# A decoder block's convolution columns: weight blocks as the stationary operand, tokens moving

### What does this kernel compute?

```python
def _causal_conv(x, w):
    c = x.shape[-1]
    return lax.conv_general_dilated(
        x, w[:, None, :].astype(x.dtype), window_strides=(1,),
        padding=((GDN_CONV - 1, 0),), dimension_numbers=("NWC", "WIO", "NWC"),
        feature_group_count=c)

def reference(x, ...):
    h = _rmsnorm(x, ln1_w[l])
    proj = jnp.einsum("bsd,de->bse", h, w_in[l])
    gdn_qkv, gdn_z, gdn_a, gdn_b, swa_qkv, gate_a, gate_b = _split_cols(proj)
    ...
    # in _gdn_branch:
    qkv = jax.nn.silu(_causal_conv(qkv, conv_w))
```

### What was edited?

Six groups use a new function, `turned_group`: the weight blocks of 128 columns are the stationary operand and the 256 tokens move. Channels then stand in the rows of the accumulators. The turns, the `stage` tile, ScalarE's two reads and its copy to `xc` are gone; VectorE reads each bank into `xc`, times a row of the tokens' norm factors that a third small transfer spreads over all partitions. The convolution's four steps begin one step earlier. The core of the diff:

```diff
@@ -168,6 +167,7 @@
         qc = sb("qc", [P, NG, TT * P], F32, 196.25)
         sc = sb("sc", [P, 4 * P], F32, 199.25)
         pt = sb("pt", [P, 4 * P], F32, 202.25)
+        rstd1_row = sb("rstd1_row", [P, TT * P], F32, 201.25)
 
         gates = sb("gates", [P, 2, 4, TT, N], F32, 144)
         o_a = sb("o_a", [P, TT, HG, P], F32, 206.5)
...
@@ -536,6 +536,7 @@
                 pool.dma_start(r_rows.rearrange("(t p) -> p t", p=P), rstd1).then_inc(ev["r_moved"], 16)
                 pool.wait_ge(ev["r_moved"], 16)
                 pool.dma_start(rstd1_swa, r_rows.rearrange("(p r) -> p r", r=TT)).then_inc(ev["r_moved"], 16)
+                pool.dma_start(rstd1_row[:], r_rows.partition_broadcast(P)).then_inc(ev["r_moved"], 16)
 
             pool.wait_ge(ev["w_pt"], 2 * HS)
             pool.wait_ge(ev["w_pv"], 2 * HS)
...
@@ -639,6 +640,32 @@
                                 steps[place // 2]()
                             place += 1
 
+            def turned_group(q, g, after):
+
+                place = 0
+                for pair in range(4):
+                    for t in range(TT):
+                        for m in (2 * pair, 2 * pair + 1):
+                            if t == 0:
+                                pe.wait_ge(lo_ready, 8 * q + m + 1)
+                            if m == 0:
+                                pe.wait_ge(acc_free, 2 * g + 1 + t)
+                            for kk in range(2):
+                                for b in range(2):
+                                    at = P * (2 * t + b)
+                                    for a, (w, v) in enumerate(((hi, st_hi), (lo, st_hi), (hi, st_lo))):
+                                        last = pe.matmul(acc[:, t, TT * P * b:TT * P * b + TT * P],
+                                                         w[:, m % PIECES, kk, at:at + P], v[:, 2 * m + kk, :],
+                                                         start=m == 0 and kk == 0 and b == 0 and a == 0,
+                                                         stop=m == 7 and kk == 1 and b == 1 and a == 2)
+                            if t == 1:
+                                last.then_inc(piece_used, 1)
+                            elif m == 7:
+                                last.then_inc(acc0_done, 1)
+                            if place % 2 and place // 2 in after:
+                                after[place // 2]()
+                            place += 1
+
             def turn(src, dst, done):
 
                 for b in range(4):
...
@@ -728,22 +755,12 @@
                           tokens=one_parity if g >= 6 else None)
 
 
-            def b_turn(n):
-                def step():
-                    pe.wait_ge(acc_free, 2 * (GB_ + n) + 4)
-
-                    if n == 0:
+            def b_ss(n):
+                def step():
+                    if n:
+                        pe.wait_ge(ev["b_nl"], n)
+                    else:
                         pe.wait_ge(ev["a_stored"], 6)
-                    elif n == 1:
-                        pe.wait_ge(ev["b_xc"], 1)
-                    elif n <= 5:
-                        pe.wait_ge(ev["b_nl"], n - 1)
-                    turn(lambda t, b: stage[:, t, P * b:P * b + P], tbv, ev["b_turned"])
-                return step
-
-            def b_ss(n):
-                def step():
-                    pe.wait_ge(ev["b_xc"], n + 2)
                     pe.wait_ge(ev["b_sqlo"], n + 1)
                     for a in range(2):
                         for part in (sq_hi, sq_lo):
...
@@ -828,11 +845,12 @@
                     after[2] = ab_back
                 if gi == 1:
                     after[7] = g_sums
-                if 1 <= gi <= 6:
-                    after[1] = b_turn(gi - 1)
                 if 2 <= gi <= 5:
                     after[6] = b_ss(gi - 2)
-                group(QB + gi, GB_ + gi, 8, st_hi, st_lo, after=after)
+                if gi < 6:
+                    turned_group(QB + gi, GB_ + gi, after)
+                else:
+                    group(QB + gi, GB_ + gi, 8, st_hi, st_lo, after=after)
 
 
             W = [wk[:, 2 + n, :] for n in range(4)]
...
@@ -1253,14 +1271,6 @@
                 def step():
                     for a in steps:
                         a()
-                return step
-
-            def b_xc(n):
-                def step():
-                    if n:
-                        act.wait_ge(ev["b_conv"], 16 * n)
-                    act.wait_ge(ev["pad_made"], 1)
-                    f(xc[:, :, CONV - 1:CONV - 1 + TT * P], tbv, ACT.Copy, (ev["b_turned"], n + 1), ev["b_xc"])
                 return step
 
             def b_sigmoid(n):
...
@@ -1320,8 +1330,6 @@
                 if gi >= 2:
                     steps[0] += [b_sigmoid(n - 1)]
                 steps[2] += [w_exp(h, t)]
-                if 1 <= gi <= 6:
-                    steps[2] += [b_xc(n)]
                 if 2 <= gi <= 5:
                     steps[3] += [b_square(n - 1)]
                     steps[7] += [b_norm(n - 1)]
...
@@ -1335,11 +1343,9 @@
                 if t and gi < 7:
                     steps[6] += [w_load(h + 1)]
                 steps = {m: both(*a) for m, a in steps.items() if a}
-                if gi < 6:
-                    dst, before = lambda t: stage[:, t], (ev["b_turned"], gi) if gi else None
-                else:
-                    dst, before = lambda t, a=4 * (gi - 6): zs[:, t, a:a + 4, :].rearrange("p h d -> p (h d)"), None
-                ahead(QB + gi, 8, steps, read_out=read_out(QB + gi, GB_ + gi, 8, dst, before=before))
+                z_read = () if gi < 6 else read_out(QB + gi, GB_ + gi, 8, lambda t, a=4 * (gi - 6):
+                                                    zs[:, t, a:a + 4, :].rearrange("p h d -> p (h d)"))
+                ahead(QB + gi, 8, steps, read_out=z_read)
 
             def gate(g, cnt, which, i):
 
...
@@ -1770,13 +1775,34 @@
                         (ev["w_pv"], n + 1), ev["w_o"])
                 return step
 
+            def conv_rows(gi):
+
+                def read(t):
+                    tt_(xc[:, 2 * t:2 * t + 2, CONV - 1:CONV - 1 + TT * P],
+                        acc[:, t].rearrange("p (b n) -> p b n", n=TT * P), bcast(rstd1_row[:], 1, [P, 2, TT * P]),
+                        ALU.mult, None, acc_free)
+
+                def first():
+                    if gi:
+                        dve.wait_ge(ev["b_conv"], 16 * gi)
+                    else:
+                        dve.wait_ge(ev["pad_made"], 1)
+                        dve.wait_ge(ev["r_moved"], 48)
+                    dve.wait_ge(acc0_done, GB_ + gi + 1)
+                    read(0)
+
+                def second():
+                    dve.wait_ge(piece_used, 8 * (QB + gi) + 8 + PIECES)
+                    read(1)
+                return first, second
+
             def b_conv(n, j):
 
                 y, e = y2[n % 2], e2[n % 2]
 
                 def step():
                     if j == 0:
-                        dve.wait_ge(ev["b_xc"], n + 1)
+                        dve.wait_ge(acc_free, 2 * (GB_ + n) + 4)
                         if n >= 2:
                             dve.wait_ge(ev["b_out"], n - 1)
                     for b in range(4):
...
@@ -1895,7 +1921,7 @@
                     steps[2] += [b_silu(n - 1)]
                 if 1 <= gi <= 6:
                     for j in range(CONV):
-                        steps[3 + j] += [b_conv(n, j)]
+                        steps[2 + j] += [b_conv(n, j)]
                 if gi == 7:
                     steps[3] += [z_clamp(6)]
                     steps[5] += [z_out(6)]
...
@@ -1909,7 +1935,8 @@
                 if 3 <= gi <= 6:
                     steps[1] += [b_scaled(n - 2)]
                 steps = {m: both(*a) for m, a in steps.items() if a}
-                ahead(QB + gi, 8, steps, more_steps=lambda m, gi=gi: stored_sums(8 * (QB + gi) + m))
+                ahead(QB + gi, 8, steps, read_out=conv_rows(gi) if gi < 6 else (),
+                      more_steps=lambda m, gi=gi: stored_sums(8 * (QB + gi) + m))
 
             def gate(q, g, which, i):
                 gt = gates[:, which, bass.ds(i, 1)].rearrange("p o t n -> p (o t) n")
...
```

More of the change, by code:

```diff
@@ L98 @@
     x_square sincos table ab_hi ab_split a_sq a_ss a_ln a_rs a_t2 a_t12 a_newton a_roped a_turned a_stored
-    ab_padded ab_products ab_copied g_exps b_turned b_xc b_conv b_clamp b_sig b_silu b_sq b_sqhi b_sqlo b_ss b_nl b_rn b_out b_z w_q
+    ab_padded ab_products ab_copied g_exps  b_conv b_clamp b_sig b_silu b_sq b_sqhi b_sqlo b_ss b_nl b_rn b_out b_z w_q
     w_scores w_masked w_nm w_exp w_pturned w_pt w_pv w_rs w_o n_load n_cols n_kv n_rows n_rk
@@ L159, in build_block @@
         rope_s = sb("rope_s", [P, 2, TT, P], F32, 198)
-        stage = sb("stage", [P, TT, N], F32, 180)
         xc = sb("xc", [P, HS, TT * P + CONV], F32, 184)
@@ L728, in _ @@
                           tokens=one_parity if g >= 6 else None)
-            def b_turn(n):
-                def step():
```

(19 more changed lines are left out.)

### What does the profiler show before the change?

One profiled execution on the slowest core, in us unless ns is written; L12 is line 12 of the kernel. 1 busy time (PEld: TensorE's weight loads), 2 busy tenths in 40 slices (PEclk: granted clock), 3 DMA queues, 4 the chain that ended last, 5 costly groups with the idle time before them and its releaser, 6 DMA issues.

```text
span 1502.7 us, 19550 instructions
## 1 busy us (share of the span) xinstructions
PE 1495.5 (100%) x7458; PEld 1259.1 (84%) x7458; DVE 1142.9 (76%) x1362; ACT 810.6 (54%) x917; POOL 129.1 (9%) x169
## 2 busy tenths in 40 slices
PE   9999999999999999999999999999999999999999
PEld 7888888888888888888888888888888888888887
DVE  6877756878777877776766777778989566578978
ACT  6555444676664544544444545456656445465654
POOL 6000000000041100100000112110000111110000
PEclk9999999999999999999999999999999999999999
DMA  8878897745545444445799888766877666666874
GB/s 292 216 256 296 301 342 265 236 160 168 171 166 165 144 140 148 145 154 197 264 322 324 272 285 297 249 224 218 302 263 266 193 188 194 193 219 217 306 290 146
DMA packets 156889, 345.37 MB, mean 230 GB/s; under 512 B 8336, under 2 KB 8848, under 8 KB 153488
## 3 DMA queue, kind: packets, MB, share of 16 engines
q1 hardware_dynamic: 148960, 317.09, 62.8%
q0 software_dynamic: 6592, 25.17, 4.7%
q10 hardware_dynamic: 1264, 2.13, 0.4%
HBM read 317.11 MB, written 27.26 MB: 229 GB/s over the span
## 4 chain that ended last, share of the span: by engine, by line
PE 90%; DVE 5%; DMA 3%; ACT 1%; issue 1%; SPq 0%; POOL 0%; ACTq 0%; DVEq 0%; POOLq 0%
PE banks L630 44%; PE banks L1007 16%; PE banks L1053 9%; PE banks L1010 8%; PE banks L1075 5%; DVE lo L2188 3%; DMA raw<-in_w_ff 2%; PE banks L646 1%; DVE t_sums L2219 1%; DMA early_sum<-in_w_ff 1%; PE banks L904 1%; PE banks L913 1%; PE banks L764 0%; PE banks L653 0%; PE banks L788 0%
## 5 line engine op out<-in xcount | busy, mean ns | idle before, releaser
L1569 DVE TENSOR_TENSOR lo<-raw,hi 128x1024 fp32r<-128x1024 f32 x383 | 471.6, 1236 | 254.4 <-ACT hi L1108 252.8
L1108 ACT ACTIVATE hi<-raw 128x1024 fp32r<-128x1024 f32 x383 | 404.6, 1059 | 437.8 <-PE banks L630 258.8
L630 PE MATMUL banks<-hi,st 128*128 128x512 f32 x1584 | 499.7, 397 | 0.1
L630 PEld LDWEIGHTS banks<-hi,st 128*128 128x128 f32 x1584 | 290.7, 189 | 54.8 <-DVE lo L1569 0.5
L1007 PE MATMUL banks<-st,hi 128*128 128x512 f32 x1024 | 321.6, 395 | 0.0
L630 PE MATMUL banks<-lo,st 128*128 128x512 f32 x792 | 309.6, 391 | 0.0
L1010 PEld LDWEIGHTS banks<-st,lo 128*128 128x128 f32 x1024 | 192.4, 188 | 45.4
L1519 ACT ACTIVATE hi<-raw 128x1024 fp32r<-128x1024 f32 x160 | 169.0, 1061 | 110.6 <-PE banks L1075 61.4
L2188 DVE TENSOR_TENSOR lo<-raw,hi 128x1024 fp32r<-128x1024 f32 x160 | 192.9, 1222 | 21.0 <-ACT hi L1519 15.2
L1010 PE MATMUL banks<-st,lo 128*128 128x256 f32 x1024 | 201.2, 278 | 0.0
L630 PEld LDWEIGHTS banks<-lo,st 128*128 128x128 f32 x792 | 149.4, 189 | 31.5
(11 more groups left out here) (312 smaller groups left out, 1646.6 us busy)
## 6 DMA issues: line engine op xcount, KB each, us to landing
raw<-in_w_ff SPq DMA_DIRECT2D x116, 1024.0 KB, 5.9
raw<-in_w_in SPq DMA_DIRECT2D x99, 1024.0 KB, 5.1
raw<-w_sums SPq DMA_DIRECT2D x24, 1024.0 KB, 5.1
raw<-in_w_out SPq DMA_DIRECT2D x16, 1024.0 KB, 7.4
early_sum<-in_w_ff SPq DMA_DIRECT2D x12, 1024.0 KB, 8.0
w_sums<-early_sum SPq DMA_DIRECT2D x12, 1024.0 KB, 9.4
late_sum<-in_w_ff POOLq DMA_DIRECT2D x12, 1024.0 KB, 5.9
w_sums<-late_sum POOLq DMA_DIRECT2D x12, 1024.0 KB, 5.5
```

The lines of the kernel that those rows point to most:

```text
L630: last = pe.matmul(acc[:, t], x_t, v[:, (i + more) % PIECES, kk, :], start=m == 0 and kk == 0 and a == 0, stop=m == n - 1 and kk == 1 and ...
L1108: act.activation(hi[:, (i + more) % PIECES], raw[:, i // 2 % RAW, 2 * (i % 2):2 * (i % 2) + 2, :], ACT.Copy)\
L1569: dve.tensor_tensor(lo[:, (i + more) % PIECES], raw[:, i // 2 % RAW, 2 * (i % 2):2 * (i % 2) + 2, :], hi[:, (i + more) % PIECES].bitcast(F ...
```

### What were the times without the change?

| what | value |
|---|---|
| median of 3 runs | 1504.73 us (1503.73 to 1505.4) |
| the profiled execution's own time | 1504.53 us |
| its span in the profile | 1502.7 us |
| TensorE (PE) busy | 1495.5 us, 100% |
| weight loads (PEld) busy | 1259.1 us, 84% |
| VectorE (DVE) busy | 1142.9 us, 76% |
| ScalarE (ACT) busy | 810.6 us, 54% |
| chain that ended last, PE's share | 90% |
| chain that ended last, DVE's share | 5% |
| mean granted TensorE clock | 0.999 |

### What was expected?

TensorE was taken to bound the stretch; 1504.7 + 3.6 (products) - 4.7 (turns) + 4.1 (stalls, put at 4 us in the text) gave about 1508 us, expected between 1502.5 and 1514.

### Faster or slower?

About level: a run takes 0.21% more time than it did.

The kernel after takes 1507.88 us (median of 12 runs, 1506.04 to 1508.91) beside 1504.37 us before (12 runs): a ratio of 1.0021, with a 95% interval of 1.0014 to 1.0029. By the medians it is slower by 3.5 us. The profiled execution took 1508.21 us, its span is 1506.3 us.

A forecast was written before the change was run, and what follows sets the result against it.

The forecast's parts named there:

- TensorE bounds the stretch: In the six groups' stretch, TensorE runs without gaps, every other engine feeds it, and so it sets the time.
- Products of half the width add 3.6 us: Six groups on TensorE: 192 products of 256 columns (22.5 us a group) replace 96 of 512 (21.9 us), adding about 3.6 us.
- The turns give back 4.7 us: On TensorE, six turns of eight blocks go, each 0.79 us from its start to the next product, 4.7 us together.
- VectorE's reads stop TensorE for 4 us, 2.4 of it in the second group: Late accumulator reads stall TensorE: second group about 2.4 us, third 0.8, other three 0.3 each; 4 us of new stalls.
- The strongest way to the other side: Convolution begun one step earlier fills VectorE's gaps, reads come in time, no stall, 1503.5 us; chance of faster 0.11.

### Why the forecast came out right, and two of its terms did not

The kernel after is slower by 0.21% (1507.88 us beside 1504.37), because the six groups now make twice as many products of half the width, which costs TensorE 6.2 us where the turns that it is spared give back 5.2, and because VectorE reads the accumulators late, which costs 2.3 us more. Three steps, each tried on the chip, lead from the one kernel to the other; this is the time from the first attention scores to the last in that stretch:

| kernel | us | step |
|---|---|---|
| before | 179.04 | |
| products halved, all else as before | 185.28 | +6.24 |
| halved products with weight blocks stationary, no turns, ScalarE reads (without the norm factor) | 180.09 | -5.19 |
| after: VectorE reads | 182.43 | +2.34 |

The run times point the same way: with the products halved alone the kernel took 1510.05 us (ratio 1.0039), and the kernel after with ScalarE in VectorE's place as the reader 1504.82 us (ratio 1.0005).

Point by point:

- *TensorE bounds the stretch.* Right. With the products halved and nothing else changed their cost came through, 1.11 us in a group, with no new wait.
- *Products of half the width add 3.6 us.* Too small: 6.2 us. The forecast took 117 ns a product from a small product of the same form in the trace of before. That pace is that trace's alone: the product of 256 columns starts every 120 ns in the six groups, and so does the unchanged small product in the trace after and in those of all five experiments. 192 products of 120 ns are 23.0 us, 96 of 228 ns 21.9 us, 1.1 us a group. A difference between two nearly equal sums was taken from one row, and 2.5 ns in a pace of 120 are 2.9 us over 1,152 products.
- *The turns give back 4.7 us.* Nearly: 5.2 us. With the turns alone taken out a group was shorter by 0.88 to 0.93 us, where the forecast had 0.79 from the turn's first block to the next product. That interval ends too soon: the two products behind a turn take 0.08 us longer than such a pair does otherwise.
- *VectorE's reads stop TensorE for 4 us, 2.4 of it in the second group.* The mechanism is right, the size too large: 2.3 us, of which 1.27 us is the wait for the second group's first read, and 0.17 to 0.25 us stands at each of four later changes of groups. The read ended at 275.07 us, close to the 274.5 that was forecast (its own rows, sums to 274.0 and a read of 0.7, give 274.7), but the forecast held it against the time at which TensorE ended the group in the kernel before, 272.07. TensorE itself now reached the place only near 273.95, the start at 275.22 less the wait, since two groups of slower products lay before it. A loss on the bounding engine gives its suppliers time.
- *The strongest way to the other side: no stall, 1503.5 us (its terms add up to 1503.6).* With the reads off VectorE there was no wait for a read, and the kernel took 1504.82 us: the same as before and not faster, since the halved products eat what the turns give.

The two wrong sizes, 2.6 us too little for the products and 1.7 us too much for the stalls, with 0.5 us too little for the turns, nearly cancelled; that the forecast of 1508 us met 1507.88 is in part that.

Putting VectorE's read ahead of the stored sums of weights, which it had behind them, did not help (1507.52 us, ratio 1.0023): the wait of 1.27 us went, and waits of 0.4 and 0.8 us came later, in the third group and at the fourth group's start. The two reads, 1.2 us of VectorE in either order, stand ahead of a small copy for the gates; ScalarE waits for that copy before it makes its next parts of the weights, and VectorE waits for those in turn, so the delay is passed on to the next group. With ScalarE as the reader that chain stood 1.2 us earlier and the waits were gone; the copy alone moved ahead of the reads was not tried.

### What carries over to other kernels?

Swapping the operands so that a result needs no turn is not free where the moving side gets narrower: set the pace of the narrow product, over many of them and more than one trace, against the turns, before anything else. A read of an accumulator that moves to a busier engine is priced at the next group's first product, against the time at which the changed TensorE gets there; and moving that read in the engine's order only moves the wait when another engine needs what stands behind both places.

### What did the runs show of the hardware?

At a granted clock of 1.00, TensorE's upper level of 2.4 GHz, products of fp32r operands that each load their own 128 columns of weights started every 227 to 228 ns at 512 columns, 120 ns at 256 (117.5 in the trace of before alone) and 112 ns at 128. Half the columns took 53% of the time, a quarter 49%, so below 256 columns there was almost nothing more to gain; splitting into quarters cost 127 us in this kernel.

The Trainium skill's page "TensorE: Matmul & The Clock Gate" gives, under "LDWEIGHTS (loading the stationary operand)", a load time of the weight columns divided by 1.2, in ns, 107 ns for 128 columns as an estimate; the 112 ns of the quarter products lie close to it. The same page's formula under "Back-to-back issue gap", columns over 2.4 plus 2.5 ns, would by an estimate price two halves at only 2.5 ns over one whole; the page says that it counts too little at small widths, since the weight load is left out. Here the difference was 12 ns, and the measurement decides.

TensorE takes the same pace whichever operand is stationary: 120 ns with the weight blocks loaded and the tokens moving, and in the run of halved products, with the tokens loaded, 27 products from 242.43 to 245.66 us, 120 ns too.
